# One hybrid decoder layer: x tiles turned by products with a scaled diagonal, and small loads, coefficients and roots moved

### Which function is being tuned?

```python
def rms_norm(x, w):
    x32 = x.astype(jnp.float32)
    y = x32 * lax.rsqrt(jnp.mean(x32 * x32, axis=-1, keepdims=True) + EPS)
    return (y * w.astype(jnp.float32)).astype(x.dtype)

hn = rms_norm(h, norm_mix_w[l])
proj = hn @ w_in[l]
conv_a = proj[..., :D_CONV]
conv_g = proj[..., D_CONV:2 * D_CONV]
ssm_u = proj[..., 2 * D_CONV:]
y_conv = conformer_conv(conv_a, conv_g, ...)   # v = a * sigmoid(g), 31 taps, LayerNorm, silu
y_ssm = s5_mixer(ssm_u, ...)
h = h + jnp.concatenate([y_conv, y_ssm], axis=-1) @ w_out[l]
h = h + memory_cross_attention(rms_norm(h, norm_x_w[l]), rms_norm(mem, norm_mem_w[l]), ...)
h = h + hierarchical_moe(rms_norm(h, norm_ffn_w[l]), ...)
return rms_norm(h, final_norm_w)
```

### Which lines change?

x is no longer scaled by VectorE. VectorE writes a diagonal of the tile's scales (the identity times the reciprocals), and TensorE multiplies the raw rows by it, which turns and scales them at once; all tiles are turned ahead of the projection, with the turns of the coefficients between them. The small rows are loaded by ScalarE's queue and the coefficients' inputs by GpSimd's, and the slabs follow x on SyncE's without a wait. The variance step of every norm is folded into ScalarE's root. The first two gates stand ahead of the scaling of the memory rows. In the final norm the reciprocal runs one tile ahead.

```diff
-    xs0 = [sb(f"xs0_{i}", at_kb, [P, D]) for i, at_kb in enumerate((150, 154, 164.5, 168.5))]
+    scale_x = sb("scale_x", 150, [P, NT, P])
...
-            for t in range(NT):
-                turn_rows(nx, xs0[t % 4], t, (4, 5) if t % 2 else (6, 7), "x")
-
+            def turn_scaled(t):
+
+                banks = (4, 5) if t % 2 else (6, 7)
+                pe.wait_ge(nx.scaled, t + 1)
+                take(*banks)
+                for c in range(KD):
+                    b = banks[c // 4]
+                    last = nc.tensor.matmul(bank[b][:, (c % 4) * P:(c % 4 + 1) * P], h[:, t, c * P:(c + 1) * P],
+                                            scale_x[:, t, :], start=True, stop=True)
+                    if c % 4 == 3:
+                        give(b, last, ("x", t, c // 4))
+
+            def project_in(w, i, half):
+                b = 2 * w + half
+                take(b)
+                for k in range(KD):
+                    last = nc.tensor.matmul(bank[b][:], slab[w][:, k, i * P:(i + 1) * P],
+                                            xT[:, k, half * BANK:(half + 1) * BANK],
+                                            start=(k == 0), stop=(k == KD - 1))
+                give(b, last, ("agu"[w], i, half))
+
+            for t in range(NT // 2):
+                turn_scaled(t)
             pe.wait_ge(poles_in, 16 * 3)
             pe.wait_ge(consts_ready, 3)
             for i in range(3):
                 last = turn(bank[2][:, i * NP:(i + 1) * NP], a_raw[:, i, :], NP)
             give(2, last, "a_raw")
+            for t in range(NT // 2, NT - 1):
+                turn_scaled(t)
             pe.wait_ge(late_params_in, 16 * 3)
+            take(3)
             for ri in range(2):
                 for p in range(NP):
                     o = (ri * NP + p) * CH
                     last = turn(bank[3][:, o:o + CH], c_raw[:, ri, p * P:(p + 1) * P], CH)
             give(3, last, "c_raw")
-
-
-            for n in range(2):
-                slab_loaded(pe, n)
+            turn_scaled(NT - 1)
+
+            pe.wait_ge(nx.stored, NT // 2)
+            for w in range(2):
+                slab_loaded(pe, w)
+                project_in(w, 0, 0)
+            pe.wait_ge(nx.stored, NT)
             for i in range(KC):
                 for half in range(2):
-                    if i == 0:
-                        pe.wait_ge(nx.stored, (half + 1) * NT // 2)
-                    for w, b in ((0, half), (1, 2 + half)):
-                        take(b)
-                        for k in range(KD):
-                            last = nc.tensor.matmul(bank[b][:], slab[w][:, k, i * P:(i + 1) * P],
-                                                    xT[:, k, half * BANK:(half + 1) * BANK],
-                                                    start=(k == 0), stop=(k == KD - 1))
-                        give(b, last, ("ag"[w], i, half))
+                    if i > 0 or half > 0:
+                        for w in range(2):
+                            project_in(w, i, half)
             slab_loaded(pe, 2)
             for i in range(KC):
                 for half in range(2):
-                    b = 4 + half
-                    take(b)
-                    for k in range(KD):
-                        last = nc.tensor.matmul(bank[b][:], slab[2][:, k, i * P:(i + 1) * P],
-                                                xT[:, k, half * BANK:(half + 1) * BANK],
-                                                start=(k == 0), stop=(k == KD - 1))
-                    give(b, last, ("u", i, half))
+                    project_in(2, i, half)
...
                 sp.dma_start(h[:, t, :], x_rows[t]).then_inc(x_in[t], 16)
-            sp.dma_start(a_raw[:, 0, :], A_re[0].rearrange("(n g) p -> n (g p)", g=2)).then_inc(poles_in, 16)
-            sp.dma_start(a_raw[:, 1, :], A_im[0].rearrange("(n g) p -> n (g p)", g=2)).then_inc(poles_in, 16)
-            sp.dma_start(dt_raw[:], log_dt[0].rearrange("(n g) -> n g", g=2)).then_inc(poles_in, 16)
-            sp.wait_ge(params_in, 16 * 9)
             load_slab(0)
             load_slab(1)
-            sp.dma_start(c_raw[:, 0, :].rearrange("h (g p) -> h g p", p=NS),
-                         C_re[0].rearrange("g h p -> h g p")).then_inc(late_params_in, 16)
-            sp.dma_start(c_raw[:, 1, :].rearrange("h (g p) -> h g p", p=NS),
-                         C_im[0].rearrange("g h p -> h g p")).then_inc(late_params_in, 16)
-            sp.dma_start(par[:, 48:56], norm_ffn_w[0].rearrange("(p c) -> p c", p=P)).then_inc(late_params_in, 16)
             load_slab(2)
-            sp.wait_ge(nx.scaled, 7)
+            full(sp, ("x", 6, 1))
...
+            pool.dma_start(a_raw[:, 0, :], A_re[0].rearrange("(n g) p -> n (g p)", g=2)).then_inc(poles_in, 16)
+            pool.dma_start(a_raw[:, 1, :], A_im[0].rearrange("(n g) p -> n (g p)", g=2)).then_inc(poles_in, 16)
+            pool.dma_start(dt_raw[:], log_dt[0].rearrange("(n g) -> n g", g=2)).then_inc(poles_in, 16)
+            for ri, c in enumerate((C_re, C_im)):
+                pool.dma_start(c_raw[:, ri, :].rearrange("h (g p) -> h g p", p=NS),
+                               c[0].rearrange("g h p -> h g p")).then_inc(late_params_in, 16)
+            pool.dma_start(par[:, 48:56], norm_ffn_w[0].rearrange("(p c) -> p c", p=P)).then_inc(late_params_in, 16)
...
-                act.wait_ge(norm.var, t + 1)
-                nc.scalar.activation(st[:, 1, t:t + 1], st[:, 1, t:t + 1], ACT.Sqrt).then_inc(norm.root, 1)
...
+            for w, r in ((norm_mix_w, 0), (norm_x_w, 8), (norm_mem_w, 16), (norm_ffn_w, 24)):
+                act.dma_start(rows_raw[r:r + KD, :], w[0].rearrange("(c p) -> c p", p=P)).then_inc(params_in, 16)
+            for i, w in enumerate((conv_b, conv_ln_w, conv_ln_b, ssm_D.rearrange("a g c -> a (g c)"))):
+                act.dma_start(rows_raw[32 + 4 * i:36 + 4 * i, :],
+                              w[0].rearrange("(c p) -> c p", p=P)).then_inc(params_in, 16)
+            act.dma_start(taps_raw[0:TAPS * KC, :], conv_w[0].rearrange("k (c p) -> (k c) p", p=P))\
+               .then_inc(params_in, 16)
+            act.wait_ge(consts_ready, 1)
             for t in range(NT):
-                if t + 1 < NT:
-                    act.wait_ge(x_in[t + 1], 16)
-                    act_squares(nx, h[:, t + 1, :], t + 1, junk_x[:], stat)
+                act.wait_ge(x_in[t], 16)
+                act_squares(nx, h[:, t, :], t, junk_x[:], stat)
                 act_root(nx, t, stat)
+
+            def conv_gates(i, half):
+                n = 2 * i + half
+                if n > 0:
+                    act.wait_ge(v_ready, n + 1)
+                src = full(act, ("a", i, half))
+                nc.scalar.activation(conv_a[:], src[:], ACT.Copy).then_inc(conv_a_ready, 1)
+                act.wait_ge(conv_a_ready, n + 1)
+                nc.scalar.sem_inc(bank_free[half], 1)
+                src = full(act, ("g", i, half))
+                nc.scalar.activation(conv_sg[:], src[:], ACT.Sigmoid).then_inc(conv_sg_ready, 1)
+                act.wait_ge(conv_sg_ready, n + 1)
+                nc.scalar.sem_inc(bank_free[2 + half], 1)
+
             act.wait_ge(trig_in, 1)
             nc.scalar.activation(t16[:, 9], t16[:, 4], ACT.Sin).then_inc(trig_out, 1)
             nc.scalar.activation(t16[:, 10], t16[:, 4], ACT.Sin, scale=0.5).then_inc(trig_out, 1)
             act.wait_ge(mem_in, 16)
-            act.wait_ge(nx.scaled, NT)
+            full(act, ("x", NT - 1, 1))
             for t in range(MT):
                 act_squares(nm, mem_rows[:, t, :], t, junk_m[:], stat_m)
+            for t in range(MT):
                 act_root(nm, t, stat_m)
+            for half in range(2):
+                conv_gates(0, half)
+            for t in range(MT):
                 act_scale(nm, mem_rows[:, t, :], mem_rows[:, t, :], t, stat_m)
-
-
-            for i in range(KC):
+            for i in range(1, KC):
                 for half in range(2):
-                    n = 2 * i + half
-                    if n > 0:
-                        act.wait_ge(v_ready, n + 1)
-                    src = full(act, ("a", i, half))
-                    nc.scalar.activation(conv_a[:], src[:], ACT.Copy).then_inc(conv_a_ready, 1)
-                    act.wait_ge(conv_a_ready, n + 1)
-                    nc.scalar.sem_inc(bank_free[half], 1)
-                    src = full(act, ("g", i, half))
-                    nc.scalar.activation(conv_sg[:], src[:], ACT.Sigmoid).then_inc(conv_sg_ready, 1)
-                    act.wait_ge(conv_sg_ready, n + 1)
-                    nc.scalar.sem_inc(bank_free[2 + half], 1)
+                    conv_gates(i, half)
...
-            dve_var(nx, 0, stat)
-            for s in range(NT + 3):
-                if s < NT:
-                    if s + 1 < NT:
-                        dve_var(nx, s + 1, stat)
-                    dve_rstd(nx, s, stat)
-                    dve.wait_ge(nx.rstd, s + 1)
-                    if s >= 4:
```

(78 more changed lines are left out.)

### Where does the old version spend its time?

One profiled execution on the slowest core, in us unless ns is written; L12 is line 12 of the kernel. 1 busy time (PEld: TensorE's weight loads), 2 busy tenths in 40 slices (PEclk: granted clock), 3 DMA queues, 4 the chain that ended last, 5 costly groups with the idle time before them and its releaser, 6 DMA issues.

```text
span 1417.6 us, 14872 instructions
## 1 busy us (share of the span) xinstructions
PE 1261.1 (89%) x5499; PEld 841.7 (59%) x5499; DVE 735.1 (52%) x988; ACT 477.1 (34%) x649; POOL 393.0 (28%) x489
## 2 busy tenths in 40 slices
PE   4999988999789998999996389999899989999980
PEld 4444447768578765888885356666545655456530
DVE  5699999738432133243444735665305644046503
ACT  3210021335332253244322125545215543145313
POOL 6087878999000000000000002222113211132110
PEclk8999997899899999999998589999999999999995
DMA  9100410332240130001005857999999999899956
GB/s 307 40 1 0 148 60 1 104 104 90 89 168 1 60 135 0 30 31 58 32 31 219 330 193 288 353 384 393 405 382 375 389 399 401 334 379 401 397 203 255
DMA packets 68234, 282.37 MB, mean 199 GB/s; under 512 B 12320, under 2 KB 20592, under 8 KB 43584
## 3 DMA queue, kind: packets, MB, share of 16 engines
q1 hardware_dynamic: 56256, 259.82, 47.0%
q0 software_dynamic: 8384, 17.21, 5.0%
q10 hardware_dynamic: 3520, 4.36, 0.8%
HBM read 260.91 MB, written 29.88 MB: 205 GB/s over the span
## 4 chain that ended last, share of the span: by engine, by line
PE 72%; DMA 10%; SPq 6%; DVE 5%; ACT 3%; issue 3%; POOL 0%; ACTq 0%; POOLq 0%; DVEq 0%
PE bank L690 10%; PE bank L691 10%; PE bank L692 10%; DMA raw<-moe_w 7%; PE bank L560 6%; SPq L1077 6%; PE bank L914 5%; PE bank L514 4%; PE bank L943 4%; PE bank L646 4%; PE bank L570 4%; PE bank L907 3%; PE bank L734 2%; PE bank L770 2%; PE bank L590 1%
## 5 line engine op out<-in xcount | busy, mean ns | idle before, releaser
L1698 DVE TENSOR_TENSOR raw_lo<-raw,whi 128x2048 fp32r<-128x2048 f32 x78 | 176.2, 2287 | 99.7 <-ACT whi L1636 99.5
L1296 POOL DMA_INDIRECT h_rows<-yb,rows_of_block x34 | 60.1, 1768 | 425.9 <-ACT yb L1616 425.9
L1695 DVE SCALAR_TENSOR_TENSOR yT<-conv_in,taps,yT 128x1024 f32<-128x1024 f32 x120 | 165.6, 1380 | 4.4
L1636 ACT ACTIVATE whi<-raw 128x2048 fp32r<-128x2048 f32 x78 | 144.7, 1906 | 29.2 <-DMA raw<-moe_w 29.2
L914 PE MATMUL bank<-raw,xw 128*64 128x512 f32 x576 | 130.8, 596 | 0.0
L560 PE MATMUL bank<-xT,slab 128*128 128x512 f32 x256 | 112.4, 602 | 2.2 <-ACTq L1389 2.2
L1695 DVE SCALAR_TENSOR_TENSOR hid<-hid,gate_of_row,bank 64x512 f32<-64x512 f32 (+1 forms) x34 | 25.1, 739 | 150.5 <-PE bank L692 60.6
L1270 POOL MEMSET upper<- 128x128 f32 x1 | 0.2, 205 | 342.1 <-PE bank L692 342.1
L1615 ACT ACTIVATE yb<-bank 64x512 f32<-64x512 f32 (+1 forms) x34 | 20.2, 594 | 212.9 <-PE bank L943 147.4
L1290 POOL DMA_INDIRECT xg<-xn_rows,rows_of_block x34 | 64.8, 1905 | 97.1 <-DVE rows_of_block L1692 66.3
L690 PE MATMUL bank<-whi,xw_hi 128*128 128x512 f32 x208 | 84.3, 405 | 6.6 <-issue 6.6
(11 more groups left out here) (331 smaller groups left out, 2543.8 us busy)
## 6 DMA issues: line engine op xcount, KB each, us to landing
raw<-moe_w SPq DMA_DIRECT2D x192, 1024.0 KB, 24.3
h<-x SPq DMA_DIRECT2D x16, 512.0 KB, 6.8
slab<-w_in SPq DMA_DIRECT2D x3, 2048.0 KB, 14.2
slab<-xk_w SPq DMA_DIRECT2D x2, 2048.0 KB, 10.3
slab<-xv_w SPq DMA_DIRECT2D x2, 2048.0 KB, 9.9
slab<-w_out SPq DMA_DIRECT2D x2, 2048.0 KB, 8.7
w_rows<-xq_w SPq DMA_DIRECT2D x8, 512.0 KB, 3.5
h_rows<-h SPq DMA_DIRECT2D x8, 512.0 KB, 2.8
```

The source lines that it names most:

```text
L1636: nc.scalar.activation(whi[to % NHIGH][:], raw[piece % NRAW][:], ACT.Copy)\
L1695: return V.scalar_tensor_tensor(out=out, in0=a, scalar=s, in1=b, op0=op0, op1=op1)
L1698: return V.tensor_tensor(out, a, b, op)
```

### How long did it take before?

| what | value |
|---|---|
| median of 3 runs | 1421.18 us (1416.4 to 1421.39) |
| the profiled execution | 1419.33 us, span 1417.6 us |
| TensorE busy | 1261.1 us (89%) |
| VectorE busy | 735.1 us (52%) |
| ScalarE busy | 477.1 us (34%) |
| GpSimd busy | 393.0 us (28%) |
| granted TensorE clock, 10 to 20 us | 1.00 |
| granted TensorE clock, 20 to 32 us | 0.72 |
| granted TensorE clock, 32 to 60 us | 0.88 |
| granted TensorE clock, 67 to 185 us | 1.00 |

### Faster or slower?

The edit hardly moved the run time (-0.41%).

The kernel takes 1412.47 us (median of 18 runs, 1410.11 to 1418.2) against 1419.53 us before (18 runs): 7.06 us less, a ratio of 0.9959 with a 95% interval of 0.9947 to 0.997. The profiled execution took 1411.39 us with a span of 1409.6 us, against 1419.33 and 1417.6. TensorE was busy for 1262.5 us against 1261.1, VectorE for 729.1 us against 735.1.

The account below looks back on a forecast made before the run. The front was taken as bounded by TensorE and VectorE in turn, the later at the rotation ending it. Sum: 1421.2 - 2.5 (rotation) - 1 (final norm) - 1 (other norms) and about 0.7 (clock) gives 1416.0 us; range 1408 to 1423.

Parts of the forecast that it names:

- The start near 10.5 us: Front, TensorE: the first turn of x was expected near 10.5 us, as a term of the projection's start.
- 26 us for turning x by products: Front, TensorE: turning 8 x tiles by products costs up to 28 us, taken as 26 because that stretch had idle steps.
- The strongest way to slower: Front: products at half clock, some 6 us a tile, projection near 58 us, time about 1438 us; chance of slower 0.07.
- The projection near 40 us: Front, TensorE: after start, turning and c_raw turns (1.7 to 3.3 us), projection begins near 40 us instead of 35.14.
- 2.2 us of clock and 2.17 us of stall given back: Projection, TensorE: denser start keeps the clock, returning 2.2 us; the 2.17 us stall on ScalarE goes too.
- The convolution at 70 to 71 us, the rotation between 223 and 224 us: VectorE: convolution starts with one gate left behind the fourth projection group; rotation follows the state inputs, about 2.5 us earlier.
- 0.7 us for the clock behind the rotation: After the front: about 0.7 us gained for the clock; TensorE's idle time before the chunk outputs was to shrink too.
- 1 us in the final norm: Kernel's end: reciprocal one tile ahead, near 1.5 instead of 1.81 us a tile, less about 1.3 for later first scaling.
- 1 us in the other norms: Norms other than the final one: shorter roots bring another 1 us.

### Why the prediction came out as it did

The time, 1412.47 us, lies within the range given (1408 to 1423), 3.5 us below the value predicted (1416.0). About half of that is the base: the forecast counted 5.2 us down from a median of three runs of 1421.2 us, and the kernel before takes 1419.53 us over 18 runs. The gain was 7.06 us.

**The main cause.** In the kernel before, ScalarE finished the norm of the memory rows ahead of the first gates of the convolution. That norm needs two small VectorE steps for each tile, and these stand behind VectorE's chain of coefficients; the convolution, 31 taps on VectorE for each of four channel blocks, waits for the gates. So VectorE sat idle for 8.00 us, and TensorE for 2.17 us. With the gates put back there alone the changed kernel took 1420.15 us against 1412.47, and nothing of its gain was left; with the early gates alone, and the memory norm's variance folded into its root so that they need not wait, the kernel before took 1413.63 us, a ratio of 0.9948 where the whole change has 0.9959. So the early gates carry the gain. The full change is no faster than this part alone, although its products are worth 3.6 us (1416.07 us with x scaled by VectorE and transposed) and its final norm about 2: its small rows, issued by ScalarE, land at 20.7 instead of 11.9 us, and every turn waits for them. With their issue back on GpSimd, ahead of the coefficients' loads, the kernel took 1402.94 us.

**The start near 10.5 us: wrong by 10 us.** TensorE's first turn was put 1.5 us ahead of the 12.03 us of the kernel before, and it came at 20.81 us. This is the step that failed worst. No reason for the earlier start was given. The issue from ScalarE is indeed quicker (the taps' load is issued at 4.05 us, where GpSimd issued it at 6.19), but the load lands 16.6 us after its issue, where GpSimd's took 5.7 us. The slabs are not the reason: held back until the rows had landed, they left TensorE's start at 20.48 us. Whether it is ScalarE's queue beside the 4 MB of x, or the coefficients' loads that GpSimd now issues at the same time, stays open. The Trainium skill, DMA: Bandwidth & Descriptors, section "Issuing engine by pattern", says that loads issued from SyncE and ScalarE are generally faster; here they landed later, and the measurement decides.

**26 us for turning x by products: too much by 8.5 us.** The 128 records of the eight x tiles take 9.18 + 6.26 + 2.05 = 17.5 us. The row they were sized by, 3.47 us for 8 products of the same shapes, comes from a stretch (217 to 221 us) in which the granted clock was 0.61; at a granted clock of 1.00 eight products took 2.02 us, and VectorE's two stores, reciprocal and diagonal set the pace at 2.16 us a tile. The row was read without the clock of its own stretch. The strongest way to slower, products at half clock for 6 us a tile and 1438 us in all, did not come, and was priced too high: twice 2.02 us is 4.0 us a tile, an estimate from the row at full clock, and the slowest tile with a row of its own, with the small rows issued by GpSimd again, took 3.68 us. Nor does its time follow: a projection 18 us later, added to the 1416.0 us, is 1434 us.

**The projection near 40 us: right, 40.88, but by luck, as two misses cancel.** The sum of a start 10 us too early and a turning 8.5 us too long looks like a good prediction and is none. It hid what lay in the start: with the small rows issued by GpSimd again the projection began at 33.84 us and the kernel took 9.5 us less by the medians, 7.5 by the ratios to the kernel before.

**2.2 us of clock and 2.17 us of stall given back: right.** The 384 records took 164.97 us, 27.5 us for 64; there is no gap in them. With x scaled by VectorE and turned by transposes again, the granted clock from 20 to 45 us was 0.66 and the same records took 166.95 us; with products it was 1.00 up to the projection. It is not so in every execution: with only the final norm as before, the last x tile took 3.08 us instead of 2.05 and the projection began 1.00 us later.

**The convolution at 70 to 71 us, the rotation between 223 and 224 us: nearly right.** They came at 71.08 and 224.18 us. The reason given was that the rotation would follow TensorE's state inputs, near 223 us. These ended at 224.0 us, 1.5 us later than before and not 0.5 to 1; but the rotation started without a wait, as VectorE's own taps ended at 224.1. What was missed is that the coefficients, too, end only at 70.8 us, because they begin later and are held up twice by GpSimd's products of gates, for 2.0 us together, so that VectorE's stream and no longer a gate set the start of the convolution. With the early gates alone in the kernel before, the rotation did follow TensorE: VectorE waited 1.76 us for it, at 222.61 us.

**0.7 us for the clock behind the rotation: too small.** The gain was 2.8 us at the means of the convolution's norm, most of it clock, of which 1.15 were lost again up to the last gated products of the state model; 1.66 stay.

**1 us in the final norm: too small.** The pace was sized at 1.5 us and is 1.25 us: between two scalings only the reciprocal of the next tile is left, and it adds 0.07 us. The first scaling comes 1.29 us later after the root's table load, as had been allowed for. From the root to the last scaling 2.80 us are saved, and with the final norm put back alone the kernel took 1414.55 us, 2.1 us more, with intervals that overlap.

**1 us in the other norms: wrong.** From the last gated products of the state model to the last scattered rows 0.59 us were gained, over a stretch of 1025 us with two norms of eight tiles each. In the first of them one variance step of 0.17 us had been on the chain of waits, and the root that takes it in is 0.09 us longer; in the second the variance was made during the root's table load and cost nothing.

### What carries over to other kernels?

An in-order engine carries its waits to everything behind them: look at what stands in its stream ahead of the work that the bottleneck engine needs first, and move whatever waits for a late result behind it. When loads move to another queue, look in a trace for how long loads take to land on that queue at that time and what else is loaded beside them, not for how fast they are issued. And when a predicted time comes out right, hold each of its terms against the trace all the same; here two errors of 8.5 and 10 us cancelled and hid a further gain of 7.5 to 9.5 us.

### What did the runs show of the hardware?

The same nine small loads, beside the same 4 MB of x, let TensorE start at 12.0 to 12.1 us when GpSimd issued them and at 20.5 to 21.5 us when ScalarE did, whether or not slabs followed x. In the latter case GpSimd issued the coefficients' loads beside them. From 8 to 12 us, while these took 39% of the DMA engines' time, ScalarE's queue moved 28 packets, against 73 in the 4 us before.

VectorE's short steps are held up by GpSimd's work. These are VectorE's and GpSimd's timelines of the changed kernel:

```profile
58.09 0.42 DVE L1716 TENSOR_TENSOR b_raw<-b_raw,t 128x256 f32<-128x256 f32 x1
58.55 1.39 DVE L1716 TENSOR_TENSOR bbar<-bbar,b_raw 128x256 f32<-128x256 f32 x1
...
69.39 1.19 DVE L1713 SCALAR_TENSOR_TENSOR ph<-ph 128x16 f32<-128x16 f32 x1
```

```profile
58.40 1.26 POOL L1174 TENSOR_TENSOR conv_in<-conv_a,conv_sg 128x512 f32<-128x512 f32 x1 [13.35 <-ACT conv_sg L1392]
69.29 1.26 POOL L1174 TENSOR_TENSOR conv_in<-conv_a,conv_sg 128x512 f32<-128x512 f32 x1 [9.63 <-ACT conv_sg L1392]
```

A step of 0.42 us took 1.39, and one of 0.17 us took 1.19. Each began just after one of GpSimd's products of gates and ended just after its end (58.55 + 1.39 = 59.94 and 58.40 + 1.26 = 59.66; 69.39 + 1.19 = 70.58 and 69.29 + 1.26 = 70.55). Together it is 2.0 us on the chain of coefficients, which is a price of the early gates. With the gates put back the same first step took 0.43 us and the coefficients ended at 68.2 instead of 70.8 us; 0.5 us of this is an earlier end of the turning in that execution. The Trainium skill, SBUF — State Buffer, section "SBUF: two separate sides", says that VectorE's instructions with two SBUF inputs and GpSimd's take turns at a shared pair of ports, and that the one that starts later waits for the whole instruction of the other; these rows agree.

The root with its scale and the bias from a tile took 0.29 us, where the root without them took 0.20 us. The Trainium skill, ScalarE: Activation LUTs, section "What ACT_TABLE_LOAD costs", gives about 93 ns for an operand of one value per partition, which agrees.
